# Forward DFT with positions ordered even first, then odd, and the mirrored frequencies taken from the same half sums

## The edit

Positions are permuted on the host: all even ones, then all odd ones (tables, position features, decay, masks). In the prologue the two halves of a product are kept apart as E and O, 8 matmuls each in a bank of its own. ScalarE copies E to SBUF, and VectorE makes E + O and E - O from it, which are the two stored tiles. The number of stores and their size stay. The sign-turned copies `a_tp` and `d_tp` go. In the Hyena phase the transposes read every second token, and the sign-turned copy holds only the odd half; the number of matmuls there stays.

```diff
-        S.op("dve", lambda e: e.tensor_scalar(out=a_tp[:, :, :], in0=a_t[:, :, :], scalar1=sm(C_SGN),
-                                              scalar2=None, op0=ALU.mult), reads=["a_t", "small"],
-             writes=["a_tp"])
...
-        kst = [A.s(f"kst{i}", [128, 512], F32) for i in range(2)]
+        kst = [A.s(f"kst{i}", [128, 512], F32) for i in range(4)]
+        est = [A.s(f"est{i}", [128, 512], F32) for i in range(2)]
...
-        for q in range(32):
-            jt, m = q // 2, q % 2
+        for jt in range(16):
             ri, j = jt // 8, jt % 8
...
-                for s_ in range(16):
-                    ins = e.matmul(bank, lhsT=fw[:, s_, :], rhs=src[:, s_, :], start=(s_ == 0),
-                                   stop=(s_ == 15))
...
+            (bE, nE), (bO, nO) = (BANKS[0], BANKS[1]) if jt % 2 == 0 else (BANKS[3], BANKS[4])
+            src, sname = (a_t, "a_t") if ri == 0 else (d_t, "d_t")
+            for half, (bank, bname) in enumerate(((bE, nE), (bO, nO))):
+                def mm(e, fw=fw, bank=bank, src=src, half=half):
+                    ins = None
+                    for s_ in range(8):
+                        ins = e.matmul(bank, lhsT=fw[:, half * 8 + s_, :], rhs=src[:, half * 8 + s_, :],
+                                       start=(s_ == 0), stop=(s_ == 7))
+                    return ins
+                S.op("pe", mm, reads=[fn_, sname], writes=[bname])
+            if jt + NR < 16:
                 load_fw(jt + NR)
-            ks = kst[q % 2]
-            copy_op("act", ks[:, :], bank, [bname], [f"kst{q % 2}"])
-            S.dma("pool", khat[l, slot], ks[:, :], reads=[f"kst{q % 2}"], writes=["khat"])
-            if q % 2 == 1:
-                ada_step()
+            es, esn = est[jt % 2], f"est{jt % 2}"
+            copy_op("act", es[:, :], bE, [nE], [esn])
...
+            S.op("dve", lambda e, bO=bO, es=es, kb_=kb_: e.tensor_tensor(
+                out=kb_[:, :], in0=bO, in1=es[:, :], op=ALU.add), reads=[nO, esn], writes=[kbn_])
+            S.op("dve", lambda e, bO=bO, es=es, km_=km_: e.scalar_tensor_tensor(
+                out=km_[:, :], in0=bO, scalar=-1.0, in1=es[:, :], op0=ALU.mult, op1=ALU.add),
+                reads=[nO, esn], writes=[kmn_])
+            S.dma("pool", khat[l, ri * 16 + j], kb_[:, :], reads=[kbn_], writes=["khat"])
+            S.dma("pool", khat[l, ri * 16 + 8 + j], km_[:, :], reads=[kmn_], writes=["khat"])
+            ada_step()
...
-        ztp = A.at("ztp", [128, 16, 256], BF16, HT_OFF + NF * 4096)
+        ztp = A.at("ztp", [128, 8, 256], BF16, HT_OFF + NF * 4096)
...
+                                a_ = src[:, c, 256 * (t % 8) + t // 8:256 * (t % 8) + t // 8 + 1]
+                                sel_ = bass.AP(tensor=a_.tensor, offset=a_.offset,
+                                               ap=[[a_.ap[0][0], 128], [2, 128]])
...
-                    in_=src[:, c, t * 128:(t + 1) * 128], identity=identb[:, :])
+                    in_=sel_, identity=identb[:, :])
...
-            S.op("dve", lambda e: e.tensor_scalar(out=ztp[:, :, :], in0=zt[:, :, :], scalar1=sm(C_SGN),
-                                                  scalar2=None, op0=ALU.mult), reads=["zt", "small"],
+            S.op("dve", lambda e: e.tensor_scalar(out=ztp[:, :, :], in0=zt[:, 8:16, :], scalar1=-1.0,
+                                                  scalar2=None, op0=ALU.mult), reads=["zt"],
                  writes=["ztp"])
...
-                            ins = e.matmul(bank[:, 0:256], lhsT=fw[:, s_, :], rhs=zsrc[:, s_, :],
+                            rhs = ztp[:, s_ - 8, :] if (m == 1 and s_ >= 8) else zt[:, s_, :]
+                            ins = e.matmul(bank[:, 0:256], lhsT=fw[:, s_, :], rhs=rhs,
                                            start=(s_ == 0), stop=(s_ == 15))
...
+_PERM = np.concatenate([np.arange(0, NT, 2), np.arange(1, NT, 2)])
...
+    fwd = fwd[:, _PERM, :]
```

More of the change, by code:

```diff
@@ L489, in prologue @@
                 writes=["d_t"])
-        a_tp = A.at("a_tp", [128, 16, 512], BF16, KD_OFF)
-        d_tp = A.at("d_tp", [128, 16, 512], BF16, KD_OFF + 16 * 512 * 2)
-        S.op("dve", lambda e: e.tensor_scalar(out=a_tp[:, :, :], in0=a_t[:, :, :], scalar1=sm(C_SGN),
-                                              scalar2=None, op0=ALU.mult), reads=["a_t", "small"],
-             writes=["a_tp"])
-        S.op("dve", lambda e: e.tensor_scalar(out=d_tp[:, :, :], in0=d_t[:, :, :], scalar1=sm(C_SGN),
-                                              scalar2=None, op0=ALU.mult), reads=["d_t", "small"],
-             writes=["d_tp"])
         NR = 6
         ring = [A.s(f"fw{i}", [128, 16, 128], BF16) for i in range(NR)]
-        kst = [A.s(f"kst{i}", [128, 512], F32) for i in range(2)]
+        kst = [A.s(f"kst{i}", [128, 512], F32) for i in range(4)]
+        est = [A.s(f"est{i}", [128, 512], F32) for i in range(2)]
         def load_fw(jt):
@@ L506, in prologue @@
             load_fw(jt)
-        for q in range(32):
-            jt, m = q // 2, q % 2
+        for jt in range(16):
             ri, j = jt // 8, jt % 8
-            slot = ri * 16 + j + 8 * m
             fw = ring[jt % NR]
             fn_ = f"fw{jt % NR}"
[L513 to L517, removed]
-                for s_ in range(16):
-                    ins = e.matmul(bank, lhsT=fw[:, s_, :], rhs=src[:, s_, :], start=(s_ == 0),
-                                   stop=(s_ == 15))
-                return ins
-            S.op("pe", mm, reads=[fn_, sname], writes=[bname])
-            if m == 1 and jt + NR < 16:
-                load_fw(jt + NR)
-            ks = kst[q % 2]
-            copy_op("act", ks[:, :], bank, [bname], [f"kst{q % 2}"])
-            S.dma("pool", khat[l, slot], ks[:, :], reads=[f"kst{q % 2}"], writes=["khat"])
-            if q % 2 == 1:
-                ada_step()
+            (bE, nE), (bO, nO) = (BANKS[0], BANKS[1]) if jt % 2 == 0 else (BANKS[3], BANKS[4])
[9 more added lines that the diff above has]
+            if jt + NR < 16:
+                load_fw(jt + NR)
+            es, esn = est[jt % 2], f"est{jt % 2}"
+            copy_op("act", es[:, :], bE, [nE], [esn])
+            kb_, kbn_ = kst[(jt % 2) * 2], f"kst{(jt % 2) * 2}"
+            km_, kmn_ = kst[(jt % 2) * 2 + 1], f"kst{(jt % 2) * 2 + 1}"
+            S.op("dve", lambda e, bO=bO, es=es, kb_=kb_: e.tensor_tensor(
[6 more added lines that the diff above has]
+            ada_step()
@@ L1133, in hyena_phase @@
                 j, m = q // 2, q % 2
-                zsrc, zname = (zt, "zt") if m == 0 else (ztp, "ztp")
+                zname = "zt" if m == 0 else "ztp"
                 kbt, kbn = kb[q % NKB], f"kb{q % NKB}"
@@ L1140, in hyena_phase, with mm @@
                     bank, bname = banks[ri]
-                    def mm(e, fw=fw, bank=bank, zsrc=zsrc):
+                    def mm(e, fw=fw, bank=bank, m=m):
                         ins = None
                         for s_ in range(16):
-                            ins = e.matmul(bank[:, 0:256], lhsT=fw[:, s_, :], rhs=zsrc[:, s_, :],
+                            rhs = ztp[:, s_ - 8, :] if (m == 1 and s_ >= 8) else zt[:, s_, :]
+                            ins = e.matmul(bank[:, 0:256], lhsT=fw[:, s_, :], rhs=rhs,
                                            start=(s_ == 0), stop=(s_ == 15))
                         return ins
-                    S.op("pe", mm, reads=[f"fwr{q_ % NF}", zname], writes=[bname])
+                    S.op("pe", mm, reads=[f"fwr{q_ % NF}", "zt", zname], writes=[bname])
                 if m == 1 and j + PF < 8:
@@ L1373, in _hyena_consts @@
     decay = np.exp(-t * deltas[None, :]).astype(np.float32)
-    zT = np.ascontiguousarray(np.tile(z, (nblk, 1)).T)
-    dec = np.tile(decay, (nblk, 1)).reshape(16, 128, 256).transpose(1, 0, 2)
-    pos = np.arange(NT)
+    zT = np.ascontiguousarray(np.tile(z, (nblk, 1))[_PERM].T)
+    dec = np.tile(decay, (nblk, 1))[_PERM].reshape(16, 128, 256).transpose(1, 0, 2)
+    pos = np.arange(NT)[_PERM]
     wn = (pos < L).astype(np.float32).reshape(16, 128).T
```

## What the kernel has to compute

```python
def hyena_filters(L, ...):
    h = jnp.sin(f1_freq * (z @ f1_w + f1_b))
    h = jnp.sin(f2_freq * (h @ f2_w + f2_b))
    k = (h @ f3_w).reshape(L, HY_DIRS, HY_ORDER, HY_WIDTH)      # 2 x 2 x 256 = 1024 columns
    k = k * decay[:, None, None, :]
    return k / (jnp.sum(jnp.abs(k), axis=0, keepdims=True) + 1e-6)

def two_sided_fft_conv(z, kf, kb):
    L = z.shape[1]
    filt = jnp.concatenate([kf, jnp.zeros_like(kf[:1]), kb[:0:-1]], axis=0)
    zf = jnp.fft.rfft(z, n=2 * L, axis=1)
    ff = jnp.fft.rfft(filt, axis=0)
    return jnp.fft.irfft(zf * ff[None], n=2 * L, axis=1)[:, :L]

def hyena_mixer(...):
    z = v
    for o, gate in enumerate((x1, x2)):
        conv = two_sided_fft_conv(z, k[:, 0, o], k[:, 1, o])
        z = gate * (conv + hy_bias[o] * z)
    return z
```

## The kernel as it stood

| what | value |
|---|---|
| time before, median of 2 runs | 3717.67 us (3608.07 to 3827.26) |
| the profiled execution's own time | 3618.12 us |
| its span on the slowest core, core 0 | 3616.6 us |
| mean granted TensorE clock of the cores | 0.806 to 0.811 of full speed |
| TensorE matmul busy | 2627.9 us (73%) |
| VectorE, ScalarE, GpSimd busy | 1391.8, 977.5, 515.2 us |
| the two prologues with their filter transforms | about 0 to 265 us and 265 to 524 us |

### One profiled run, no edit

The page is one execution under the profiler, slowest core; times in us unless marked ns, Lnnn a source line. Parts: engine busy times, 40 slices in busy tenths (PEclk is TensorE's granted clock), DMA queues, the critical chain, the costliest instruction groups (busy, mean ns, idle before and its releaser), DMA issues.

```text
span 3616.6 us, 45054 instructions; the slowest of 8 cores (3599.9 to 3616.6 us)
## 1 busy us (share of the span) xinstructions
PE 2627.9 (73%) x14276; PEld 1272.4 (35%) x14448; DVE 1391.8 (38%) x2708; ACT 977.5 (27%) x1733; POOL 515.2 (14%) x584
## 2 busy tenths in 40 slices
PE   5485683757657776849999956567567777599998
PEld 1241242423223253614444433223223553244444
DVE  5305304444444552461122245345346434322113
ACT  2012015246146310032211152542543000511221
POOL 0010110000000012204322200000000222223330
PEclk9995795875775787969999978558558989799999
DMA  8438541320120045504223021201202453232212
GB/s 160 92 111 162 111 128 59 73 65 23 32 65 23 7 127 165 167 20 64 31 40 47 1 42 53 55 12 52 56 12 45 148 170 121 35 47 36 36 24 94
DMA packets 164422, 254.20 MB, mean 70 GB/s; under 512 B 12958, under 2 KB 122270, under 8 KB 163614
## 3 DMA queue, kind: packets, MB, share of 16 engines
q0 software_dynamic: 85440, 92.62, 15.7%
q1 hardware_dynamic: 78752, 158.68, 13.7%
HBM read 285.15 MB, written 41.94 MB: 90 GB/s over the span
## 4 chain that ended last, share of the span: by engine, by line
PE 47%; DVE 15%; DMA 14%; issue 12%; ACT 9%; SPq 1%; POOL 1%; DVEq 1%; ACTq 0%; POOLq 0%
DMA kb<-khat 6%; PE psG L1270 6%; PE psG L1292 6%; PE psG L519 4%; DMA khat<-kst 3%; PE psS L1292 3%; PE psO L1292 3%; PE psO L1270 3%; PE psS L1270 3%; PE psG L1041 2%; DVE PT L959 2%; ACT PT L953 2%; PE psS L1201 2%; DVE tmpn L602 2%; DVE xT L640 1%
## 5 line engine op out<-in xcount | busy, mean ns | idle before, releaser
L1296 DVE SCALAR_TENSOR_TENSOR xT<-psG,modv,xT 128x512 f32<-128x512 f32 x128 | 96.2, 752 | 575.6 <-PE psG L1292 575.6
L1277 POOL TENSOR_TENSOR act<-rl 128x512 bf16<-128x512 bf16 x256 | 266.4, 1041 | 180.2 <-ACT rl L1274 180.2
L953 ACT ACTIVATE PT<-psS 128x384 bf16<-128x384 f32 (+4 forms) x384 | 198.2, 525 | 122.6 <-PE psS L942 76.5
L1292 PE MATMUL psG<-act,wr 128*128 128x512 bf16 x1004 | 230.1, 379 | 1.1
L942 PE MATMUL psS<-QT,KT 64*128 64x512 bf16 (+1 forms) x448 | 175.1, 485 | 44.2 <-ACT PT L953 42.5
L1274 ACT ACTIVATE rl<-psG 128x512 bf16<-128x512 f32 x128 | 76.4, 597 | 480.3 <-PE psG L1270 480.3
L1270 PE MATMUL psG<-hT,wr 128*128 128x512 bf16 x878 | 201.2, 379 | 0.9
L959 DVE TENSOR_TENSOR PT<-PT,ebt 128x640 bf16<-128x640 bf16 x256 | 118.5, 484 | 139.5 <-ACT PT L953 139.0
L584 PE MATMUL psG<-hT,onesm 128*128 128x512 bf16 x124 | 54.8, 618 | 124.4 <-DVE hT L576 124.2
L1292 PEld LDWEIGHTS psG<-act,wr 128*128 128x128 bf16 x1024 | 100.2, 98 | 120.8
L572 ACT ACTIVATE hT<-xT 128x512 bf16<-128x512 f32 x64 | 39.7, 626 | 378.3 <-DVE xT L640 277.6
(11 more groups left out here) (233 smaller groups left out, 4644.0 us busy)
## 6 DMA issues: line engine op xcount, KB each, us to landing
fwr<-fwd SPq DMA_DIRECT2D x64, 512.0 KB, 5.1
ivr<-inv SPq DMA_DIRECT2D x128, 256.0 KB, 3.8
wm<-w_mod POOLq DMA_DIRECT2D x24, 1024.0 KB, 11.4
fw<-fwd SPq DMA_DIRECT2D x32, 512.0 KB, 5.3
khat<-kst POOLq DMA_DIRECT2D x64, 256.0 KB, 2.4
kb<-khat SPq DMA_DIRECT2D x128, 128.0 KB, 3.3
wr<-w_down POOLq DMA_DIRECT2D x16, 1024.0 KB, 9.1
ebt<-biasbank SPq DMA_DIRECT2D x16, 960.0 KB, 5.2
```

Of the source, the lines that this page charges most:

```text
L953: S.op("act", lambda e, r0=r0, n=n: e.activation(out=pt_out(r0, n, j), in_=pS[:, (r0 - i0) * 128:(r0 - i0 + n) * 128].rearrange("p (i q) - ...
L1277: S.op("pool", lambda e, fc=fc, bs=bs, r_=r_: e.tensor_tensor(out=act[:, fc, bs], in0=r_[:, :], in1=r_[:, :], op=ALU.mult), reads=[rn_], w ...
L1292: ins = e.matmul(bank, lhsT=wt[:, fc, (dc % 4) * 128:(dc % 4 + 1) * 128], rhs=act[:, fc, bs], start=(fc == 0), stop=(fc == 7))
L1296: S.op("dve", lambda e, dc=dc, bs=bs, bank=bank: e.scalar_tensor_tensor(out=xT[:, dc, bs], in0=bank, scalar=modv[:, l, 40 + dc:41 + dc], i ...
```

## A guess before measuring

The prediction took the chain of stores, 2.9 us each, to bound the transforms once matmuls are halved. Gains of 10 and about 3 us in the second prologue and 15 us in the first, about 28 us, gave 3585 us, between 3558 and 3618.

## Measured

About level: a run takes 0.39% less time than it did.

| what | value |
|---|---|
| time after, median of 37 executions | 3602.3 us (before, beside them, median of 36: 3618.0 us) |
| ratio to the kernel before | 0.9961, 95% interval 0.9942 to 0.9980 |
| that is | 14 us faster, by the ratio (0.0039 times 3610) |
| matmuls in the filter transform of a layer | 256, where there were 512 |

A forecast was written before the change was run, and what follows sets the result against it.

The forecast's parts named there:

- a sum of 28 us: Both prologues' filter transforms: 10 us and about 3 us in the second, 15 us in the first, nothing elsewhere.
- the second half of each transform: Late part of each prologue's transform, where matmuls set the end before; the store chain takes over at 2.9 us a store.
- A term of 3 us at the start of each transform: Start of the transform: 16 matmuls instead of 32 precede the first store, about 3 us less.
- That the stores, not TensorE, take over once the matmuls are halved: Second half of the transform: TensorE time a store falls from 3.5 to 1.7 us, below the chain's 2.9 us.
- That the stores would keep their number and order: Filter transform: all 32 stores a layer and their order are left by the change.
- the 138 us of counting matmuls alone: Both transforms: gain promised by counting halved matmuls alone; the forecast took a fifth of it.
- 10 us in the second half of the second prologue, from 462 us on: Second prologue: some 18 stores left, 52 us at 2.9 us each where matmuls take 62, so 10 us less.
- 15 us in the first prologue, with the start: First prologue: somewhat longer matmul part, some 21 stores, so 15 us less.
- Nothing in the first half: First half of the transform: hardly moves, as the same bytes pass through the same queue.
- Nothing in the Hyena phase: Hyena phase: no matmul goes, so no gain counted.
- The way to the slower side, all stores at 5 us: Both transforms: table loads press closer, 64 stores take 320 us instead of 278, kernel at 3655 us; no separate chance given.

## Review

### Why the gain was half of the predicted one

The prediction said 3585 us, from a sum of 28 us; 14 us came, 7.6 us of them in the two transforms that the sum was about. It had the right limit and a wrong sum. The step that failed is the price of the second half of each transform, 10 us and most of 15 us: it took 18 stores to be left where 20 were, and with them a gain of 0.6 us a store where 0.25 us came. A term of 3 us at the start of each transform was not there at all.

The main cause of the outcome is that all stores of the spectrum declare a write of one name, so that each waits until the one before has landed. A step costs 2.83 us, 2.3 us to landing and 0.5 us to issue, while a store's matmuls now need 1.7 us. With that dependence alone taken away the changed kernel runs in 3510.7 us, ratio 0.972 to the kernel before; with it, 0.9961. The halved matmuls are hidden behind the stores.

Point by point:

- **That the stores, not TensorE, take over once the matmuls are halved: right.** On core 0 of the changed kernel, 28 of the 32 stores of one layer and 29 of the other wait for the store before. Halving the matmuls alone, without the rest of the change, gave a ratio of 0.9956.
- **That the stores would keep their number and order, and the 138 us of counting matmuls alone would mostly not come: right, with a wrong 138.** That number is half of the time of both transforms. The 512 matmuls that go are 112 us at the prediction's own 0.22 us each. With the dependence gone from both kernels, the change was worth 92 us.
- **10 us in the second half of the second prologue, from 462 us on: too large, since the count of what was left was wrong.** The prediction took 18 stores, which is 62 us divided by the 3.5 us of a product of 16 matmuls. TensorE did have only 17 products left (272 weight loads from 462.1 us on). But three more were done and not yet stored, so 20 stores were left. The stores of the kernel before from 461.5 us on, core 0:

```profile
L124 POOL DMA_DIRECT2D khat<-kst x20: 542/542/552, 461.9 to 522.3; - x20
its engine sat idle before it (us, times) until:
  DMA khat<-kst: 46.4, 17
  ACT kst L297: 8.7, 3
```

  Seventeen of them waited for the store before: the store chain was catching up with TensorE, and only the last three stores waited for a fresh product. The chain of waits, followed back from the end, names TensorE alone there because TensorE hardly paused. Twenty stores at the prediction's own 2.9 us are 58 us, so 4 us of gain instead of 10. Core 0 shows 5.2 us: from the first to the last of these 20 stores 60.5 us went by before, and 55.3 us after.
- **15 us in the first prologue, with the start: too large for the same reason.** Some 21 stores were taken to be left, and 23 were. Over all cores the last 22 steps fell from 73.7 to 68.5 us in the first prologue and from 73.1 to 67.5 us in the second, 5.2 and 5.6 us. So a step had taken 3.34 us and not the 3.5 us of the matmuls. It takes 3.09 us now and not 2.9 us, since some of the first steps of this part, beside the last table loads, take 3 to 5 us; a median leaves these out.
- **3 us at the start of each prologue: wrong.** The prediction had 32 matmuls ahead of the first store and 16 after the change. But the first store needs one product of 16 matmuls before, and two halves of 8 matmuls after. Over the eight cores the first store is issued 7.1 and 7.4 us after the first matmul in the two layers before, and 7.2 us in both after.
- **Nothing in the first half: near the truth.** By the tenth store the changed kernel was 1.4 and 1.8 us later than before. One table load more starts before the tenth store, seven instead of six. Without any such loads this part is 7.2 and 8.1 us shorter, so about 1 us a load. That fits most of the loss, but no run moved just this load.
- **Nothing in the Hyena phase: open.** The transforms, with what follows them, account for 8.6 us of the 14. On cores 0 to 3, 6 and 7 the stretch from the first transpose of this phase to the first matmul of the MLP lasted 340.1 and 339.6 us in the two layers of the changed kernel, and 340.2 and 339.0 us in the changed kernel without the chain. In kernels with the old Hyena code it lasted 342.5 and 345.0, 341.0 and 341.4, 341.7 and 343.6 us. The new code is shorter by 1 to 6 us a layer, but profiles of the old code differ by up to 3.6 us among themselves. The strided reads of the transposes cost nothing: their median stayed at 311 ns. VectorE's sign-turned copy takes 0.70 us instead of 1.29 us, four times in the kernel; no run changed it alone.
- **The way to the slower side, all stores at 5 us: did not happen.** The median landing stayed at 2.3 us.

The Trainium skill, page "DMA: Bandwidth & Descriptors", section "Anatomy of one DMA — SWDGE (gpsimd) path", puts such a DMA at about 2.0 us plus its bytes over 436 GB/s, and says that the semaphore cannot fire until the last byte is confirmed landed. For 256 KB that gives an estimate of 2.6 us. The trace of the changed kernel has 2.3 us from issue to landing and 2.83 us from one chained store to the next, so it bears the rule out within 0.3 us. That most of this time is waiting and not data fits the run without the chain, where the same stores went out every 1.7 us on average.

### What to carry to other kernels

Before work is taken off the busiest engine, ask what will stand in the chain right behind it, and price both by their own paces and their own counts: here a step had taken 3.34 us and the serial stores alone take 3.09 us, so half of the matmuls were worth 0.25 us a step. Count the steps that are left in the trace of the engine that will be the limit, here 20 stores, and do not divide a time by the pace of another engine, which had 17 products left because buffers let it run ahead. A dependence tracker that works by names turns stores to separate places into a chain if they share a name; where GpSimd or another issuing engine waits for "the DMA before" while the DMA engines are 30% busy, as here, split the name first. Two limits of nearly equal length have to be removed together, and each alone looks worthless: 14 us and 9 us here, 101 us together.

### What the runs showed that was not expected

The granted clock followed the chain. In the second part of the transform of layer 0, from its tenth store on, it was 0.95 of full speed on core 0 before, with TensorE busy 72.26 of 79.94 us, and 0.79 after, with 36.84 of 69.60 us. In the changed kernel without the dependence of store on store it was 0.97 from 183 to 219 us. The stretch of the kernel before (busy us and instructions of PE, PEld, DVE, ACT and POOL, then granted clock, DMA share, GB/s):

```profile
191.36:271.30 79.94, 72.26 (x345) 32.79 (x352) 0.92 (x5) 12.40 (x22) 12.48 (x23) 0.95 0.30 103
```

So part of this stretch after the change ran at the lower of the two levels, 1.2 GHz instead of 2.4 GHz, once TensorE had gaps. It cost little or nothing here, as no matmul stands in its chain of waits any more. But it makes TensorE's busy time a poor witness of what was removed: it fell by half in this part, from 72.26 to 36.84 us, while the matmul records fell from 345 to 140.

A store of 256 KB that was issued just behind a `wm` load of 1 MB on the same queue, with table loads beside it, took up to 12.7 us to land, against 2.3 us alone. With four such loads among them, the first nine steps of the changed kernel take 58 us in layer 0, where the 22 that follow take 68.5 us.
